# Output stage of a hybrid decoder layer: the second layer norm's statistics move from VectorE to ScalarE

## The diff under test

VectorE's last pass (out_pass2) also sums its output over the row, into mvB column 0. The four bn_stats, the bn_aggr and the shift of the second norm are gone from VectorE. ScalarE forms minus the mean, squares the shifted row with a sum beside it (its result goes into xn1 and is overwritten later), takes Ln and Exp, forms the shift and writes the norm. In ScalarE's step, the columns of the tile before now come first and with both halves together, ahead of the other work. The second norms stand one step earlier in the table, the transposes of tiles 0, 1 and 6 move (13 stays 13, 15 becomes 16, 34 becomes 33), and the columns of the small tile 0 move from step 14 to step 13 on VectorE. At the tail the norm of tile 8 stands ahead of the first up-projection copies, and tile 7's columns are shared by ScalarE (first half) and VectorE (second half).

```diff
--- before.py
+++ after.py
@@ -214,14 +214,12 @@
 OUTSEQ = [(0, 0), (0, 3), (1, 0), (0, 1), (1, 3), (1, 1), (0, 2), (1, 2)] + [(_i, _nb) for _i in range(2, 7) for _nb in range(4)]
 OUTSEQ += [(7, 2), (7, 0), (8, 2), (7, 1), (7, 3), (8, 0), (8, 1), (8, 3)]
 TAIL = len(OUTSEQ)
-LN2T_MISC = 14
-MEAN_AT, PASS1_AT, PASS2_AT, MEAN2_AT, SHIFT2_AT, LN2T_AT, COL_AT = {}, {}, {}, {}, {}, {}, {}
-for _i, _t in enumerate([(7, 8, 9, 10, 11, 13), (8, 10, 11, 12, 13, 15), (12, 13, 14, 15, 16, 18), (16, 17, 18, 19, 20, 22), (20, 21, 22, 23, 24, 26),
-                         (24, 25, 26, 27, 28, 30), (28, 29, 30, 31, 32, 34), (33, 34, 34, 35, TAIL, TAIL), (TAIL, TAIL, TAIL, TAIL, TAIL, TAIL)]):
-    for _d, _s in zip((MEAN_AT, PASS1_AT, PASS2_AT, MEAN2_AT, SHIFT2_AT, LN2T_AT), _t):
+MISC2_AT = 13
+MEAN_AT, PASS1_AT, PASS2_AT, NORM2_AT, LN2T_AT = {}, {}, {}, {}, {}
+for _i, _t in enumerate([(7, 8, 9, 10, 13), (8, 10, 11, 13, 16), (12, 14, 15, 16, 18), (16, 17, 18, 19, 22), (20, 21, 22, 23, 26),
+                         (24, 25, 26, 27, 30), (28, 29, 30, 31, 33), (33, 34, 34, 35, TAIL), (TAIL, TAIL, TAIL, TAIL, TAIL)]):
+    for _d, _s in zip((MEAN_AT, PASS1_AT, PASS2_AT, NORM2_AT, LN2T_AT), _t):
         _d.setdefault(_s, []).append(_i)
-    for _half in range(2):
-        COL_AT.setdefault(_t[5] + 1 + _half, []).append((_i, _half))
 EARLY_AT = {len(FILL) + _n: _n for _n in range(3)}
 DK = [[(0, 16), (16, 10), (26, 9), (35, 9)]] + [[(11 * _g, 11) for _g in range(4)]] * 3
 DPARTS = [(TILES[:7], TILES[7:]), (TILES[:5], TILES[5:]), (TILES[:5], TILES[5:]), (TILES[:2],) + tuple([_t] for _t in TILES[2:])]
@@ -1551,26 +1549,15 @@
         def out_pass2(i):
             rows = rows_of(TILES[i])
             e.wait_ge(ac.h, ac.at(("sdA", i)))
+            if i >= 2:
+                e.wait_ge(ac.h, ac.at(("xn1", i - 2)))
             own()
             r = RX[i % 3][0:rows, :]
-            e.scalar_tensor_tensor(out=r, in0=r, scalar=mvA[i % 2][0:rows, 3:4], in1=lnw[0:rows, 1, :], op0=ALU.mult, op1=ALU.add).then_inc(*step(("x1", i)))
-
-        def out_mean2(i):
-            rows = rows_of(TILES[i])
-            own()
-            for q in range(4):
-                e.bn_stats(out=stt2[0:rows, q, :], in_=RX[i % 3][0:rows, q * 512:(q + 1) * 512]).then_inc(*step())
-            own()
-            e.bn_aggr(out=mvB[i % 2][0:rows, 0:2], in_=stt2[0:rows, :, :].rearrange("p a b -> p (a b)")).then_inc(*step(("mvB", i)))
-
-        def out_shift2(i):
-            rows = rows_of(TILES[i])
-            m = mvB[i % 2]
-            e.wait_ge(ac.h, ac.at(("sdB", i)))
-            e.scalar_tensor_tensor(out=m[0:rows, 4:5], in0=m[0:rows, 0:1], scalar=-1.0, in1=m[0:rows, 3:4], op0=ALU.mult, op1=ALU.mult).then_inc(*step(("nrB", i)))
+            e.scalar_tensor_tensor(out=r, in0=r, scalar=mvA[i % 2][0:rows, 3:4], in1=lnw[0:rows, 1, :], op0=ALU.mult, op1=ALU.add,
+                                   accum_out=mvB[i % 2][0:rows, 0:1]).then_inc(*step(("x1", i)))
 
         def out_norms(k):
-            for d, f in ((MEAN_AT, out_mean), (PASS1_AT, out_pass1), (PASS2_AT, out_pass2), (MEAN2_AT, out_mean2), (SHIFT2_AT, out_shift2)):
+            for d, f in ((MEAN_AT, out_mean), (PASS1_AT, out_pass1), (PASS2_AT, out_pass2)):
                 for i in d.get(k, []):
                     f(i)
 
@@ -1598,21 +1585,19 @@
             if k > 0:
                 out_stats(*OUTSEQ[k - 1])
             out_norms(k)
-            if k == LN2T_MISC:
+            if k == MISC2_AT:
                 misc_input2()
         out_stats(*OUTSEQ[TAIL - 1])
-        out_shift2(7)
         out_mean(8)
         out_pass1(8)
         out_pass2(8)
-        out_mean2(8)
-        out_shift2(8)
-        bank = done(("xT", "ln2", 8, 1))
-        c0 = col_of(TILES[8])
-        for kk in range(8):
-            x = e.tensor_scalar(out=uT[:, 8 + kk, c0:c0 + 128], in0=PSb[bank][:, kk, 0:128], scalar1=modT[:, 3, 8 + kk, 0:1], scalar2=modT[:, 2, 8 + kk, 0:1], op0=ALU.mult, op1=ALU.add)
-            if kk == 7:
-                x.then_inc(PS.drained[bank], 1)
+        for i in (7, 8):
+            bank = done(("xT", "ln2", i, 1))
+            c0 = col_of(TILES[i])
+            for kk in range(8):
+                x = e.tensor_scalar(out=uT[:, 8 + kk, c0:c0 + 128], in0=PSb[bank][:, kk, 0:128], scalar1=modT[:, 3, 8 + kk, 0:1], scalar2=modT[:, 2, 8 + kk, 0:1], op0=ALU.mult, op1=ALU.add)
+                if kk == 7:
+                    x.then_inc(PS.drained[bank], 1)
 
         e.wait_ge(ac.h, ac.at(("xn1", 8)))
         done(("xT", "ln2", 8, 1))
@@ -1965,32 +1950,34 @@
             e.wait_ge(dv.h, dv.at(("mvA", i)))
             inverse_deviation(("sdA", i), mvA[i % 2], rows_of(TILES[i]), epsA)
 
-        def second_deviation(i):
-            e.wait_ge(dv.h, dv.at(("mvB", i)))
-            inverse_deviation(("sdB", i), mvB[i % 2], rows_of(TILES[i]), epsb)
-
         def second_norm(i):
             rows = rows_of(TILES[i])
             m = mvB[i % 2]
-            e.wait_ge(dv.h, dv.at(("nrB", i)))
+            r = RX[i % 3][0:rows, :]
+            e.wait_ge(dv.h, dv.at(("x1", i)))
+            e.activation(out=m[0:rows, 1:2], in_=m[0:rows, 0:1], func=AF.Copy, scale=-1.0 / D).then_inc(*step())
             if i > 0:
                 done(("xT", "ln2", i - 1, 1))
-            e.activation(out=xn1[0:rows, :], in_=RX[i % 3][0:rows, :], func=AF.Identity, bias=m[0:rows, 4:5], scale=m[0:rows, 3:4]).then_inc(*step(("xn1", i)))
+            own()
+            e.activation(out=xn1[0:rows, :], in_=r, func=AF.Square, bias=m[0:rows, 1:2], scale=1.0, accum_out=m[0:rows, 2:3]).then_inc(*step())
+            own()
+            e.activation(out=m[0:rows, 5:6], in_=m[0:rows, 2:3], func=AF.Ln, bias=epsb[0:rows, :], scale=1.0 / D).then_inc(*step())
+            own()
+            e.activation(out=m[0:rows, 3:4], in_=m[0:rows, 5:6], func=AF.Exp, scale=-0.5).then_inc(*step())
+            own()
+            e.activation(out=m[0:rows, 4:5], in_=m[0:rows, 1:2], func=AF.Copy, scale=m[0:rows, 3:4]).then_inc(*step())
+            own()
+            e.activation(out=xn1[0:rows, :], in_=r, func=AF.Identity, bias=m[0:rows, 4:5], scale=m[0:rows, 3:4]).then_inc(*step(("xn1", i)))
 
         for k in range(TAIL):
+            for i in LN2T_AT.get(k - 1, []):
+                if i > 0:
+                    columns("ln2", i, col_of(TILES[i]), 2, 3, (0, 1))
             for i in MEAN_AT.get(k, []):
                 out_deviation(i)
-            for i in MEAN2_AT.get(k, []):
-                second_deviation(i)
-            for i in SHIFT2_AT.get(k, []):
+            for i in NORM2_AT.get(k, []):
                 second_norm(i)
-            for i, half in COL_AT.get(k, []):
-                if i > 0:
-                    columns("ln2", i, col_of(TILES[i]), 2, 3, (half,))
-        columns("ln2", 6, col_of(TILES[6]), 2, 3, (1,))
-        second_norm(7)
         out_deviation(8)
-        columns("ln2", 7, col_of(TILES[7]), 2, 3, (0, 1))
 
         def up_rows(j, b):
             b0, bn = BLK[b]
@@ -2008,12 +1995,12 @@
             e.wait_ge(dv.h, dv.at(("as_conv", j)))
             e.activation(out=cbuf[:, :], in_=cbuf[:, :], func=AF.Silu).then_inc(*step(("silu", j)))
 
+        second_norm(8)
         e.wait_ge(x1_out[0].h, x1_out[0].at(6))
         e.wait_ge(x1_out[1].h, x1_out[1].at(7))
         for b in (0, 1):
             up_rows(0, b)
-        second_deviation(8)
-        second_norm(8)
+        columns("ln2", 7, col_of(TILES[7]), 2, 3, (0,))
         for b in (0, 1):
             up_rows(1, b)
         columns("ln2", 8, col_of(TILES[8]), 2, 3, (0,))
```

## What the kernel has to compute

```python
mix = jnp.concatenate([y_conv, y_mlstm], axis=-1) @ w_out
x = _layernorm(ALPHA * x + (1.0 + g1) * mix) * ln1_g + ln1_b     # first norm; x is kept
u2 = _layernorm(x) * (1.0 + sc2) + sh2                            # second norm; input of the next product
up = u2 @ w_up
...
def _layernorm(x):
    mu = jnp.mean(xf, axis=-1, keepdims=True)
    var = jnp.mean(jnp.square(xf - mu), axis=-1, keepdims=True)
    return (xf - mu) * lax.rsqrt(var + LN_EPS)
```

## Baseline

| what | value |
|---|---|
| time, median of 3 runs | 2222.97 us (2222.39 to 2223.7) |
| profiled execution, its own time | 2217.61 us |
| its span on the slowest core (core 3) | 2216.1 us; the eight cores 2194.3 to 2216.1 us |
| TensorE, VectorE, ScalarE, GpSimd busy over the span | 88%, 41%, 23%, 12% |
| granted TensorE clock, mean of core 3 | 0.957 |
| output stage and start of the up-projection, core 3 | about 984 to 1195 us |
| in 1040 to 1080 us: TensorE busy, VectorE busy, granted clock | 25.81 us, 27.87 us, 0.74 |
| in 1150 to 1170 us: TensorE busy, granted clock | 6.71 us, 0.71 |
| ScalarE, the 16 column instructions of one tile, back to back | 5.68 us |
| ScalarE, one norm pass over 128x2048 | 2.09 us |
| VectorE, the four bn_stats of the second norm, one tile | 2.47 us |

### One profiled run, no edit

The page is one execution under the profiler, slowest core; times in us unless marked ns, Lnnn a source line. Parts: engine busy times, 40 slices in busy tenths (PEclk is TensorE's granted clock), DMA queues, the critical chain, the costliest instruction groups (busy, mean ns, idle before and its releaser), DMA issues.

```text
span 2216.1 us, 34222 instructions; the slowest of 8 cores (2194.3 to 2216.1 us)
## 1 busy us (share of the span) xinstructions
PE 1953.3 (88%) x11790; PEld 1071.3 (48%) x11790; DVE 901.8 (41%) x1842; ACT 503.3 (23%) x1155; POOL 255.0 (12%) x381
## 2 busy tenths in 40 slices
PE   1445989999999998988777999999999999899997
PEld 1213444445555555544334666666666664344443
DVE  3402631002655555556773443433433431311157
ACT  1202421224344443520344111111211110000000
POOL 1100110001001010103230101111001110101000
PEclk9976989999999999999898999999999999999999
DMA  9996889685848597684377538887425555469585
GB/s 188 187 149 137 162 118 133 96 114 71 154 77 148 92 166 130 123 166 140 114 142 124 82 47 115 115 114 95 60 39 77 77 77 93 88 145 172 98 191 212
DMA packets 311352, 267.28 MB, mean 121 GB/s; under 512 B 59720, under 2 KB 296072, under 8 KB 305160
## 3 DMA queue, kind: packets, MB, share of 16 engines
q0 software_dynamic: 256720, 157.33, 54.1%
q1 hardware_dynamic: 54464, 107.76, 15.5%
HBM read 379.07 MB, written 43.31 MB: 191 GB/s over the span
## 4 chain that ended last, share of the span: by engine, by line
PE 71%; DVE 9%; DMA 8%; issue 5%; ACT 4%; another core or an unknown queue 1%; DVEq 1%; SPq 0%; POOL 0%; ACTq 0%; POOLq 0%
PE ps L974 28%; PE ps L1036 15%; PE ps L670 9%; PE ps L726 9%; PE ps L709 3%; DMA XT<-xp 2%; DMA R<-w_ada 2%; ACT uT L1744 2%; DMA D<-w_down 1%; DMA R2b<-w_ada 1%; DVE stt L1065 1%; PE ps L584 1%; PE ps L749 1%; DMA C0f<-C 1%
## 5 line engine op out<-in xcount | busy, mean ns | idle before, releaser
L1036 PE MATMUL ps<-D,zT 128*128 128x512 bf16 (+1 forms) x1584 | 350.1, 383 | 10.3 <-DMA D<-w_down 8.8
L726 PE MATMUL ps<-uT,R 128*128 128x364 bf16 x1920 | 330.4, 327 | 0.0
L974 PE MATMUL ps<-uT,WB 128*128 128x364 bf16 x1728 | 267.9, 316 | 0.0
L974 PE MATMUL ps<-uT,WC 128*128 128x364 bf16 x1728 | 267.9, 316 | 0.0
L1036 PEld LDWEIGHTS ps<-D,zT 128*128 128x128 bf16 (+1 forms) x1584 | 155.6, 100 | 204.7 <-issue 29.0
L726 PEld LDWEIGHTS ps<-uT,R 128*128 128x128 bf16 x1920 | 183.5, 99 | 115.1 <-issue 15.4
L974 PEld LDWEIGHTS ps<-uT,WB 128*128 128x128 bf16 x1728 | 166.7, 97 | 100.6 <-issue 1.7
L974 PEld LDWEIGHTS ps<-uT,WC 128*128 128x128 bf16 x1728 | 167.1, 97 | 98.9
L670 PE MATMUL ps<-R,uT 128*128 128x512 bf16 (+1 forms) x576 | 132.9, 387 | 0.0
L1628 DVE TENSOR_SCALAR abuf<-abuf,small 128x4 f32<-128x4 f32 x44 | 10.1, 229 | 293.1 <-ACT abuf L2005 293.1
L670 PE MATMUL ps<-R,uTp 128*128 128x512 bf16 x512 | 120.9, 392 | 9.5 <-DMA R<-w_in 9.5
(11 more groups left out here) (338 smaller groups left out, 2269.0 us busy)
## 6 DMA issues: line engine op xcount, KB each, us to landing
WB<-w_up POOLq DMA_DIRECT2D x18, 1024.0 KB, 11.4
WC<-w_up POOLq DMA_DIRECT2D x18, 1024.0 KB, 12.3
R<-w_ada POOLq DMA_DIRECT2D x16, 1024.0 KB, 25.5
XT<-xp SPq DMA_DIRECT2D x16, 1024.0 KB, 12.0
R<-w_in POOLq DMA_DIRECT2D x16, 1024.0 KB, 21.1
C0f<-C SPq DMA_DIRECT2D x64, 256.0 KB, 5.8
o_sC<-C0f SPq DMA_DIRECT2D x64, 256.0 KB, 5.5
R2a<-w_ada POOLq DMA_DIRECT2D x12, 1024.0 KB, 12.8
```

What stands on the lines that cost most here:

```text
L726: m = e.matmul(PSt[bank][:, 0:bn], lhsT=WT[SLOT[u]][:, k, c0:c0 + 128], rhs=uT[:, k, b0:b0 + bn], start=(k == 0), stop=(k == KC - 1))
L974: m = e.matmul(PSt[bank][:, 0:bn], lhsT=WT[SLOT[u]][:, k, c0:c0 + 128], rhs=uT[:, k, b0:b0 + bn], start=(k == 0), stop=(k == KC - 1))
L1036: m = e.matmul(PSt[bank][0:rows, :], lhsT=zT[:, k0 + k, col_of(t):col_of(t) + rows], rhs=WT[SLOT[u]][:, k, :], start=(g == 0 and k == 0), ...
```

## Timing with the edit

New time over old: 0.9880, so faster.

The changed kernel takes 2197.22 us (median of 4 runs, 2191.99 to 2198.5) against 2222.84 us for the kernel before beside it: ratio 0.9880, 95% interval 0.9863 to 0.9897. That is 25.6 us by the medians, 26.7 us by the ratio. In some executions the cores of one half of the chip or of both ran at a lower clock and took longer; all times and ratios here rest on the others. Microseconds "by the ratio" are (1 - ratio) times 2223.

A forecast was written before the change was run, and what follows sets the result against it. TensorE was taken to set the pace, held up some 40 us by ScalarE and VectorE preparing the up-projection's input. The terms summed to 38 us, less 3 for new waits, giving 2188 us, range 2178 to 2203.

The forecast's parts named there:

- the 3 us taken off: Output stage and its tail: new waits, from tile 8's norm ahead of first bank copies and row-buffer reloads behind ScalarE's norms.
- First tile's norm: Output stage: TensorE's 5.1 us wait for the first tile's second norm goes, worth 5 us.
- Small tile's columns on VectorE: Output stage: of TensorE's 9.2 us wait for the small tile's columns, 7 us go.
- ScalarE's column waits during the stage: Output stage, before transposes: 8 of 11.0 us go; tile 2 still finds tile 1's columns behind its own norm.
- The clock: TensorE's matmuls behind the two early waits return to full clock, worth 4 to 5 us.
- Start of the up-projection: Tile 6's columns end about with the last group, saving 11.5 us, plus 2 us of slow first matmuls.
- nothing behind the stage takes it back: Behind the output stage: the whole gain was to remain, as TensorE sets the pace there.
- The way in which the time could have come out slower: ScalarE's longer chain makes seven transposes wait 4 us each, tail columns stay late, no other gain: 2230 us; slower 0.03.

## Review

### Why the gain was 26 us and not the predicted 35

The forecast was 2188 us with a range of 2178 to 2203; 2197.2 us lies in its upper half. The change acts where it was said to, and the sign held. Of the 38 us that the forecast added up, two terms did not come, and the 3 us taken off and a term that was too small hid part of that.

**The main cause.** VectorE ran late in the output stage, and ScalarE and TensorE waited for what it had not yet done. Taking the second norm's statistics off VectorE, with the old order of all work, made the kernel 21.8 us faster (ratio 0.9902, 0.9882 to 0.9923). It shortened the output product, here the time from the matmuls that spread the gates to the last group of the output stage, from 158.7 to 139.1 us in the mean of the cores, which is what the whole change reaches there (138.9 us). ScalarE had the room: it is busy 24% of the span with the 2.00 us square pass per tile (23% without), and TensorE waited for its norms only 0.8 us in all. The reordering alone made the kernel 14.0 us faster (0.9937, 0.9913 to 0.9960). The whole gives 26.7 us and not 35.8. Each half by itself shortens the waits for ScalarE's columns, so they do not add: with the statistics alone those in the stage fell from 11.0 to 4.0 us, with the reordering alone five of six went, and the 11.5 us wait for columns ahead of the up-projection went in both. What the reordering adds on top is 4.9 us by the ratios (21.8 to 26.7), with intervals that overlap.

**First tile's norm, forecast 5 us: right.** TensorE's wait of 5.1 us is gone. It stays when only the order is changed, so it belongs to the statistics.

**Small tile's columns on VectorE, forecast 7 of 9.2 us: right, a little small.** The whole 9.2 us went. With the statistics alone 7.4 us stayed on one core, with the order alone 1.5 us: most of it belongs to the step at which VectorE does them.

**ScalarE's column waits during the stage, forecast 8 of 11.0 us: wrong.** The total stayed at 11.2 us. The five waits of 2 us are gone, but the change also moves tile 1's transposes one step later, and ScalarE's next work is then the deviation of tile 3 and the norm of tile 2. The prediction saw this and allowed 3 us for it. What it missed is that ScalarE stands idle for 11.34 us at the head of that list, because VectorE had not yet got to tile 3's mean, so the columns came 13 us behind their transposes. With tile 1's transposes put back one step, the column wait was gone, 5.6 us for tile 2's norm were left, and the output product took 133 us on the cores without another wait (138.9 us in the changed kernel). The kernel's time moved by 1.6 us, which its interval does not resolve.

**The clock, forecast 4 to 5 us: right.** On core 3 three groups of 16 matmuls in the old output stage took 6.10, 6.05 and 5.30 us instead of 3.62; in the changed kernel only the 32 such matmuls behind the 9.5 us wait are slow, 8.65 us instead of 7.07. That is 5.0 us less. The granted clock between 1040 and 1080 us rose from 0.74 to 0.83, not to 1.0, because of this wait. The output product on that core lost 21.0 us (159.5 to 138.5), 14.2 of them in waits (26.2 to 12.0), and the slow groups are most of the other 6.8.

**Start of the up-projection, forecast 11.5 + 2 us: wrong, the largest miss.** The step that failed is "nothing behind the stage takes it back". Tile 6's columns did end with the last group, as forecast. But the gap fell only from 11.4 to 6.4 us in the mean of the cores, and on core 3 the first 64 matmuls still took 12.42 us (12.30 before). What TensorE waited for was the first unit of up-projection weights. This load can start only when an output weight is done with, behind the group numbered 30 of 0 to 35. In the kernel before it landed at about 1156 us, as the output product ended at 1155.8, and the columns came 11.5 us behind that end, so it held nobody. In the changed kernel (core 3) its second half took 19.7 us from issue to landing instead of 16.4, and it was issued 14.3 us before the end of the output product instead of 17.4. Of the 9 us or so that the trace of the kernel before left to be won, this took back 6.4. Why the load took longer is not shown. With nearly all of this load left out the gap was zero on every core, the first 64 matmuls took 10.03 us, and the kernel ran 4.0 us faster by the ratios (5.8 us in the stretch from the gates to the up-projection's third column block); the same cut in the kernel before was worth nothing (0.9997, 0.9986 to 1.0008). GpSimd issues this load in its own order, behind its additions. The Trainium skill, page "DMA: Bandwidth & Descriptors", section "SWDGE vs HWDGE vs iDMA", says that a transfer that changes the data type can only go by GpSimd's path. In this kernel the load, from float32 weights to bfloat16, is issued by GpSimd, which agrees.

**The 3 us taken off for new waits: both reasons are real, neither cost what was said.** Tile 8's norm ahead of the first bank copies cost TensorE 1.1 us (1.0 before), but only because the late weights hid it: with the load left out this wait is 2.9 us. The reload of a row buffer hangs on ScalarE's norm, as forecast: GpSimd stood idle for 5.57 us for tile 8's rows, and its next work was the load of the weights, which was issued about 2.8 us later for it. In the kernel before this was 5.4 us, so it is no new wait, but part of why the weights are late. It is not the main part: with the statistics alone GpSimd did not wait for the reload on six of eight cores, and on five of these six TensorE still waited 3.8 to 8.1 us for the weights.

The landing inside the range owes something to luck. The two failed terms were about 8 and 8.5 us too large, and some 5 us of that were made good by the small tile's columns (2.2 us more than forecast) and by the 3 us that were not lost. With both misses removed in one kernel (tile 1's transposes put back, nearly all of the first weights left out) the gain is 40.7 us by the ratio (36 to 46 us, two runs) and 35.2 us in the stretch, against a forecast of 35 to 38 us. That kernel leaves out work, so it shows where the missing time went and not what could be had. The way in which the time could have come out slower, ScalarE's chain of steps being too long for each transposition, did not come about: 0.8 us of such waits in all.

### What to carry to other kernels

When a change removes a wait, look for what arrives next at the same place, and read from the trace when it landed, not only when it was used. Here the weight load was used 28.9 us behind its issue in the kernel before, but its second half took 16.4 us to land, which was just when the stage in front ended. So it had no slack against a shorter stage, and there it took longer as well (19.7 us). In an engine that works in order, a late arrival costs all the work behind it: put the work whose input is long there (columns in PSUM) ahead of the work that waits for another engine. And two halves of a change that shorten the same waits do not add, which only running each alone shows.

### What the runs showed of the hardware

- A row sum beside a pass is nearly free. VectorE's scalar_tensor_tensor over 128x2048 took 2666 ns with the sum and 2664 without, plus an instruction of 79 ns for reading the sum; ScalarE's took 187 ns. By the Trainium skill, page "VectorE: DVE Perf Modes", section "Two Vector instructions with no wait between them", an operation that also writes its accumulator is two instructions; the trace agrees, with the 79 ns one beside the pass.
- A wait for weights may carry no name in the list of waits. The 8.4 us stood there as "issue"; the view of the load itself names them, and leaving the load out confirmed it.
- One and the same load, issued at the same point of the program, left gaps from 3.6 us (cores 0 and 5) to 10.5 us (core 6), and its second half took 14.9 us to land on cores 0 and 5 and 21.4 us on core 6. Why the cores differ was not tried.
